# Mixer output stage of a hybrid decoder step: the output product in three split terms from resident weights, tile by tile, prepared in units of 256 tokens

### Which function is being tuned?

```
A, C, D  = group outputs, each divided by its RMS over its 256 channels; B is normalised earlier
C        = gate0 * o_compressed + gate1 * o_selected + gate2 * o_window
cat      = concat(A, B, C, D) * g_mix                      # (tokens, 1024)
x1       = x + rms(cat @ w_out, norms[1])                  # w_out is 1024 x 1024
q        = rms(x1, norms[2]) @ xa_wq * 64 ** -0.5          # xa_wq is 1024 x 256
```

### Which lines change?

`stage_residual` is gone and `stage_mix` is written out for itself, without a hardware loop.

- The weights `w_out` are loaded in 8 chunks through four slots that lie in the memory of `hT` (`w_raw`), and split once into `wh` (ACT) and `wl` (DVE), which stay resident. The scaled groups are split per unit into `yh` and `yl`.
- The product of a tile is now three terms, `yl*wh + yh*wl + yh*wh`, on fp32r operands: 48 matmuls of 128x512 instead of 16 in plain float32.
- Groups are prepared in units `u` of 256 tokens (`NU = 9`, the last of 32), two units ahead of the product, in place (`raw`, two buffers; `nsa` and `gates` one). `g_mix` isn't applied by a copy for group B, which is taken as it is, as before.
- The loads of `nsa` and `gates` come before those of `raw` on POOL; a unit's loads are followed by two of `x`.
- The product of tile n+1 is always issued ahead of the turn of tile n, also across blocks; the queries of a block come behind the first two products of the next one.

```diff
+        w_raw = hT[:].rearrange("p (s h) n -> p s (h n)", h=2)
...
+            load_nsa(0)
+            load_raw(0)
+            load_x(0)
+            load_nsa(1)
+            load_raw(1)
+            for n in range(1, 4):
+                load_x(n)
+            for u in range(2, NU):
+                load_nsa(u)
+                load_raw(u)
+                for n in (2 * u, 2 * u + 1):
+                    if n < N:
+                        load_x(n)
...
+            sp.dma_start(gm[:], I["g_mix"].rearrange("(c p) -> p c", p=P), allow_slow_non_contiguous=True).then_inc(g_loaded, 16)
+            for c in range(KC):
+                if c >= 4:
+                    sp.wait_ge(w_lo, c - 3)
+                sp.dma_start(w_raw[:, c % 4, :], I["w_out"][c * P:(c + 1) * P, :]).then_inc(w_slots[c % 4], 16)
+                if c == 3:
+                    sp.dma_start(gpost[:], I["norms"][1].partition_broadcast(P)).then_inc(g_loaded, 16)
+                    sp.dma_start(gnext[:], I["norms"][2].rearrange("(c p) -> p c", p=P),
+                                 allow_slow_non_contiguous=True).then_inc(g_loaded, 16)
...
+            def product(n):
+                u, at = n // 2, (n % 2) * P
+                if n % 2 == 0:
+                    pe.wait_ge(y_lo, u + 1)
+                if n >= 2:
+                    pe.wait_ge(posted, n - 1)
+                for c in range(KC):
+                    if n == 0:
+                        pe.wait_ge(w_lo, c + 1)
+                    for a, b in ((yl, wh), (yh, wl), (yh, wh)):
+                        for half in range(2):
+                            last = mm(p_y[0:rows(n), n % 2, half * 512:(half + 1) * 512], a[:, u % 2, c, at:at + rows(n)],
+                                      b[:, c, half * 512:(half + 1) * 512], start=(c == 0 and a is yl),
+                                      stop=(c == KC - 1 and a is yh and b is wh))
+                last.then_inc(y_mm, 1)
...
+            sum_groups(0)
+            sum_groups(1)
+            product(0)
+            for n in range(N):
+                if n + 1 < N:
+                    product(n + 1)
+                if n % TILES == 0 and n:
+                    queries(n // TILES - 1)
+                turn(n)
+                if n % 2 == 0 and 2 <= n // 2 + 2 < NU:
+                    if n >= 4 and n % TILES == 0:
+                        pe.wait_ge(q_out, 2 * (n // TILES))
+                    sum_groups(n // 2 + 2)
+            queries(NBLK)
...
+            for n in range(N):
+                first(n)
+                if n % 2 == 0 and n and n // 2 + 1 < NU:
+                    high(n // 2 + 1)
+                second(n)
+                if n % TILES == 0 and n:
+                    queries_out(n // TILES - 1)
+                if n % 2 == 0 and n and n // 2 + 2 < NU:
+                    square_groups(n // 2 + 2)
+                if n % 2 == 1 and n // 2 + 2 < NU:
+                    scale_groups(n // 2 + 2)
...
+            for n in range(N):
+                post(n)
+                if n % 2 == 0 and n and n // 2 + 1 < NU:
+                    low(n // 2 + 1)
+                if n:
+                    take(n - 1)
+                normalise(n)
+                if n % 2 == 0 and n and n // 2 + 2 < NU:
+                    combine(n // 2 + 2)
+                if n % 2 == 1 and n // 2 + 2 < NU:
+                    make(n // 2 + 2)
+            take(N - 1)
```

534 lines of the change are left out of this document (237 added, 297 removed).

### What does the profiler show before the change?

The page is one execution under the profiler, slowest core; times in us unless marked ns, Lnnn a source line. Parts: engine busy times, 40 slices in busy tenths (PEclk is TensorE's granted clock), DMA queues, the critical chain, the costliest instruction groups (busy, mean ns, idle before and its releaser), DMA issues. The chain is left out here.

```text
span 4510.9 us, 50016 instructions
## 1 busy us (share of the span) xinstructions
PE 3762.7 (83%) x18532; PEld 2697.6 (60%) x18532; DVE 1959.3 (43%) x2982; ACT 1491.7 (33%) x2438; POOL 588.2 (13%) x908
## 2 busy tenths in 40 slices
PE   8999965899995664577559986769999999999997
PEld 6778843655562552342324444458788788788875
DVE  4122135877764776332213325533453443443333
ACT  3122123344444544121102214332432343343232
POOL 2001001354555000212010100000000000000000
PEclk9999965999998677687579987789999999999998
DMA  4233222111111001635153302643343233333222
GB/s 148 88 98 121 77 58 67 49 45 31 43 29 66 6 29 59 212 121 180 40 170 103 100 28 69 216 158 94 108 135 103 100 118 118 108 112 103 75 75 77
DMA packets 260783, 421.46 MB, mean 93 GB/s; under 512 B 48291, under 2 KB 150034, under 8 KB 259090
## 3 DMA queue, kind: packets, MB, share of 16 engines
q1 hardware_dynamic: 216054, 293.06, 20.3%
q0 software_dynamic: 35248, 119.86, 8.1%
q10 hardware_dynamic: 9248, 5.46, 0.4%
HBM read 335.89 MB, written 84.50 MB: 93 GB/s over the span
## 5 line engine op out<-in xcount | busy, mean ns | idle before, releaser
L2970 PE MATMUL ff_p<-ff_h,ff_wl 128*128 128x512 f32 x1024 | 403.1, 394 | 30.6 <-DVE ff_wl L3178 23.5
L3178 DVE TENSOR_TENSOR ff_wl<-ff_w_raw,ff_w 128x2048 fp32r<-128x2048 f32 x128 | 293.4, 2292 | 309.9 <-ACT ff_w L3066 309.0
L3031 PE MATMUL ff_p<-ff_w,ff_yl 128*128 128x512 f32 x1024 | 404.1, 395 | 11.3 <-DVE ff_yl L3188 9.6
L3031 PE MATMUL ff_p<-ff_wl,ff_yh 128*128 128x512 f32 x1024 | 401.2, 392 | 0.0
L2970 PE MATMUL ff_p<-ff_hl,ff_w 128*128 128x512 f32 x1024 | 400.8, 391 | 0.0
L3031 PE MATMUL ff_p<-ff_w,ff_yh 128*128 128x512 f32 x1024 | 400.7, 391 | 0.0
L2970 PE MATMUL ff_p<-ff_h,ff_w 128*128 128x512 f32 x1024 | 400.7, 391 | 0.0
L1490 ACT ACTIVATE att_e<-att_p 128x512 f32<-128x512 f32 (+3 forms) x432 | 205.1, 509 | 311.5 <-PE att_p L1378 308.2
L3066 ACT ACTIVATE ff_w<-ff_w_raw 128x2048 fp32r<-128x2048 f32 x128 | 244.6, 1911 | 150.5 <-PE ff_p L3031 113.0
L1542 DVE TENSOR_REDUCE att_mx<-att_p 128x1 f32<-128x512 f32 (+3 forms) x432 | 230.0, 571 | 85.4 <-PE att_p L1409 60.7
L3188 DVE TENSOR_TENSOR ff_yl<-ff_y,ff_yh 128x512 fp32r<-128x512 f32 x256 | 171.4, 689 | 199.6 <-ACT ff_yh L3080 199.6
(11 more groups left out here) (726 smaller groups left out, 7068.0 us busy)
## 6 DMA issues: line engine op xcount, KB each, us to landing
ff_w_raw<-in_w_ff SPq DMA_DIRECT2D x128, 1024.0 KB, 5.3
att_raw<-scratch_feat SPq DMA_DIRECT2D x72, 256.0 KB, 4.2
scratch_feat<-proj_f SPq DMA_DIRECT2D x68, 256.0 KB, 2.0
smp_fox_kv<-in_cache_fox_kv SPq DMA_DIRECT2D x64, 256.0 KB, 5.4
smp_fox_kv<-in_cache_fox_kv POOLq DMA_DIRECT2D x64, 256.0 KB, 5.7
proj_w_raw<-in_w_in POOLq DMA_DIRECT2D x24, 512.0 KB, 4.1
proj_w_raw<-in_w_in POOLq DMA_DIRECT2D x40, 256.0 KB, 4.0
proj_x<-in_x_prompt POOLq DMA_DIRECT2D x16, 512.0 KB, 4.3
```

The lines of the kernel that those rows point to most:

```text
L2970: last = mm(p[:, bank, :], lhs(a, c), b[:, c, :], start=(c == 0 and a is wl), stop=(c == KC - 1 and a is w and b is h))
L3031: last = mm(bank, a[:, v % NY, cols], b[:, U % 2, o:o + 512], start=(q == 0 and s == 0 and a is yl), stop=(q == UB - 1 and s == 3 and a is ...
L3178: v_.tensor_tensor(wl[:, U % 2, :], w_raw[:, U % 2, :], w[:, U % 2, :].bitcast(F32), ALU.subtract).then_inc(w_lo, 1)
```

### How fast was the old version?

| | |
|---|---|
| Median of 3 runs | 4520.75 us |
| Lowest and highest | 4513.45 and 4522.64 us |
| Profiled execution: span | 4510.9 us; its own run time isn't given beside it, the nearest run took 4513.45 us |
| Busy: PE, DVE, ACT, POOL | 3762.7, 1959.3, 1491.7, 588.2 us |
| Mean granted clock of PE | 0.890 of full speed |
| Stage of the change | from 2283.6 to 2702.2 us of the span |

### What happened to the run time?

The edit saved 1.5% of the run time.

The changed kernel takes 4450.86 us in the median of 4 runs (4449.33 to 4459.84), the kernel before 4519.56 us (4 runs, 4513.45 to 4522.64). The ratio is 0.9848, 95% interval 0.9832 to 0.9864: 68.7 us faster, where 89 us were forecast. The profiled execution has a span of 4447.7 us, 63.2 less than before.

The account below looks back on a forecast made before the run. PE was taken to bound the stage from the first product on. From 4510.9 us of span, 71.4 for products and waits and 17.8 for the start leave 4421.7; adding 9.85 to reach the median gives 4432, range 4412 to 4468.

Parts of the forecast that it names:

- waits that go: First product to stage end: the rest of the 71.4 us gain beyond 48.6 of products, about 2.3 us a block included.
- Products: Output products on PE: 48 split matmuls at 0.2267 us, 10.88 a tile instead of 13.74, 48.6 us gained over 17.
- The start: Stage start to first product: smaller loads first, first product at 2322 instead of 2339.84, 17.8 us gained.
- 10.5 us more: At the start, DVE waits this long for the second unit's loads before scaling the first, until 2312.5.
- Four beside it: Four of the eight weight chunk splits run beside the first product, whose chunks last 1.4 us or more each.
- The first product at half clock: First products of the stage: 2.0 us lost at half clock, 29.62 against 27.63 for the same 64.
- The waits before the sums: PE before the sums of squares: 5.4 us lost, three waits of 0.7, two of 1.4, a last of 0.5.
- The end: Before the fourth queries: 4.6 us wait for DVE's last hT, 2.6 for slower queries, 0.6 before the last ones.
- The rival of slow preparation: PE's wait before seven sets of sums grows from about 1 to 5 us: 28 us, 4460; chance 0.15.
- Plain speed: Rival for the product: split operands run like plain float32, 0.429 us each, 165 us more, 4597; chance 0.01.
- the weight load's pace: Rival for the product: split matmuls run at 0.189 us, 9.07 a tile, 31 us less, 4401; chance 0.03.
- slower than before: Rival: late loads into single nsa and gates buffers, 14.4 us more wait seven times, 4533; decides from 22.7; chance 0.02.

Follow-up runs that it names:

- e1_plain: Changed kernel with the product in plain float32 on unsplit copies, subtractions left out, order and loads kept: 4486.96 us, ratio 0.9929.
- e8_layout: Changed kernel with terms ordered one bank at a time, split operands restrided and first in SBUF, product's PSUM tile behind the others: 4444.55 us, one run.
- e12_place: Changed kernel with early start, bank order, tail edit and reordered POOL loads, plus yh and yl placed directly ahead of wh and wl in SBUF: 4425.17 us.
- e3_start: Changed kernel with the first unit scaled and split before the second is combined, first product ahead of unit 1's sums: 4436.59 us, ratio 0.9827.
- e10_loads: Changed kernel with only POOL's loads reordered, next unit's nsa and gates between a unit's two residual tile loads: 4444.2 us, ratio 0.9837.
- e4_tail: Changed kernel, but for the last tile DVE takes turned tile 15 out of PSUM ahead of tile 16's post product: 4447.73 us, one run.
- e0_after: The changed kernel run again unaltered, as the measure for runs beside it: 4445.2 us, ratio 0.9839.
- e5_two_terms: Changed kernel without the term yl*wh, 32 matmuls a tile instead of 48, a test and no candidate: 4419.58 us, ratio 0.9782.
- e11_two_loads: Changed kernel without the term yl*wh and with POOL's nsa and gates loads between a unit's two residual tile loads: 4412.79 us, ratio 0.9762.

### Why was the prediction right, and where its steps were off?

The forecast was 4432, the result 4450.9: inside the range, the sign right, the gain 20 us too large. The mechanism was right too. The prediction put 48.6 us of the stretch from the first product to the last matmul down to faster products and 22.8 to waits that go; `e1_plain` has 24.0 for the new order there, and the split arithmetic adds 33.6 (338.0 to 304.4). So what was too large is the part of the split and the start. By the prediction's own parts:

- **Products: the term was mis-sized.** It took the pace of the earlier trace rows, 0.2267; the product has 0.2333. That is 0.32 us a tile, 5.4 us. `e8_layout` and `e12_place` show that the row's pace was to be had for the tiles of 128 tokens, from another place in memory. The row was the right kind of row. The Trainium skill, "TensorE: Matmul & The Clock Gate", section "Back-to-back issue gap", gives 131 ns in a stream or 216 ns for one matmul by itself; both are farther off than the row, at either pace.
- **The start: right mechanism, mis-sized.** 38.4 us to the first product were forecast, 46.8 came. In its steps: the first combine 2.6 us later than forecast (the stage's later start taken off); from it to the second combine 18.8 us where 13.5 were forecast; the rest as forecast (9.9 for 9.5). The step that failed is "10.5 us more" for the second unit's loads: they were charged by bytes, but from the end of combine to the landed gates there are the issues of seven transfers on POOL (4.6 us, 2310.34 to 2314.95) and then the landing of the last ones (9.6 us in the median of the start, 10.7 here). How much of that landing is the traffic beside it was not tried. `e3_start` shows that this wait, with the second unit's sums behind it, set the first product: both taken from ahead of it, it came at 36.9 us.
- **"Four beside it": the step that was left out.** The prediction held the remaining splits of weights and the second unit's scaling and split as covered by the products. They delay the first norms: 4.59 us before the first turn, and 1.7 us at half clock there and in the sums behind it. The prediction also left out that the last chunk of weights can only be loaded when chunk 3 is split: ACT waited 5.49 us for it. With `e3_start`, which splits chunk 3 earlier, the wait before the turn is gone.
- **The first product at half clock**, 2.0 us: wrong, it ran at full clock (1.00 from 2335.60 on), behind the 12 matmuls of the sums, which ran at 0.50. In `e3_start`, where PE stood idle for 8.99 us before it, it began at 0.50 and took 12.97 us to the next instruction.
- **The waits before the sums**, 5.4 us in all: right in sum (0.29, 1.41, 1.60, 1.41, 0.28 and 0.29 us, 5.3). The two of 1.4 behind queries are the forecast's to 0.01 us. Of the three of 0.7 two were 0.3 and one was 1.60, for a reason that was not forecast: late gates, as `e10_loads` shows. That the sum came out is luck in these three.
- **The end**: the wait of 4.6 us is there with 4.64, from the cause given, as `e4_tail` shows. The queries behind it cost 3.1 (forecast 2.6) and the last ones 5.60 (forecast 3.5), as the clock stayed low (0.64 over the last ones). In `e0_after`, the same kernel, they cost 1.8 and 3.76, so the prediction's sizes lie within what this place scatters.
- **The rival of slow preparation** was given a slack of 10 us, from counting. `e5_two_terms` shows that there was none: two products are 7.5 us shorter there, and the waits before the sums of units 5 and 7 grew by 7.3 and 7.8 us (1.60 to 8.93, 0.28 to 8.12). `e11_two_loads` gives back 5.2 and 4.4 us of them. Its place, POOL's load of x ahead of the gates, is the one that the rival named.
- **Plain speed, the weight load's pace, slower than before**: none came. The loads in the loop landed in 7.9 us (gates), against the point of decision at 22.7. POOL's seven issues for `nsa` and `gates` took 4.6 us beside DVE's work (2329.16 to 2333.76) and 4.7 at the stage's start, so none slipped.

Put together: 8.4 for the start, 5.4 for the pace, 6.3 at the first turn and its sums, 2.6 at the end, less 2.0 for the clock of the first product are 20.7 us. To the end of its last matmul the stage was forecast at 329.0 us and took 351.2, so 22.2 are missing and 1.5 stay without a place. The later start of the stage added 5.2 and the shorter wait for `xa_v` took 1.8 off; with some 0.5 behind the stage the span is 26.0 us above its forecast (4447.7 for 4421.7). The median is only 19.3 above, since the prediction added 9.85 us from span to median and the median lies 3.2 above the span shown. That 6.7 us of the miss were made good there is luck: 9.85 was the distance of one profile from one median.

### What carries over to other kernels?

A wait between two loads of a single buffer is not only bytes over bandwidth: count the issues on the queue behind the release, and then a landing time from a row, and ask what else the engine that waits holds back; here moving the first unit's work ahead of that wait was worth 10 us at the first product and 6 in the stage. A faster stage uncovers the queue that feeds it: the order of loads on POOL took 1.3 us of waits from this product and 10.3 from a shorter one, so look for a load that waits for a store and stands ahead of one that doesn't. And measure an edit of a few us by a stretch of the trace that it owns, when the medians scatter by more, and name the waits inside that stretch that the edit doesn't touch: here the clock behind a pause and the next stage's load moved it by one to three us.

### What was not expected of the hardware?

The spacing of matmuls of 128x512 on split operands was 0.2333 or 0.2267 us at the same granted clock of 1.00, and moving the two tiles of `yh` and `yl` in SBUF, next to `wh` and `wl`, changed it from one to the other. The order of the terms and banks did not do that. The transfers' load seems not to account for it either: two products of the changed kernel with a DMA share of 0.26 (2575 to 2580 us) and 0.55 (2590 to 2595) beside them both took 11.28 us. The tile of 32 tokens, whose stationary operand has 32 columns, went at 0.232 in the old place and in the new one.

A load of 4 KB in elements of 4 bytes landed in 2.4 us where it went out first (`gm`), in 18.7 behind 2 MB of weights (`gnext`), beside the earlier trace rows. What of that is the queue and what the traffic was not tried.
